# Moving the long convolution behind all gate and B units, three weight loads ahead of their stage, and B's chunk products around the first output product

## What was changed

The fourth B unit joins GS, and the second memory product moves ahead of the last gate unit, so that the convolution starts behind all of them. New places in SBUF let w_q load once the second memory product is done, w_o once the gate units are, and w_out (which keeps a place under the convolution's weights) behind the third convolution unit. A's products come right behind the convolution. B's products 0 to 3 come ahead of the first output product, and 4 to 7 behind it. The layer norm of block groups 1 to 3 (statistics, bias, norm, transposes) moves into loop steps, with groups 2 and 3 normed on ScalarE. The loads of the gate and up weights are respread over the steps. The diff, cut to its core:

```diff
-        zp = buf("zp", [128, NG, TW], BF16, 126976)
-        wo = buf("wo", [128, 8, D], BF16, 126976)
+        zp = buf("zp", [128, NG, TW], BF16, 0)
+        wqT = buf("wqT", [128, 8, D], BF16, 126976)
-        zc = buf("zc", [128, P, 512], BF16, 143616)
+        zc = buf("zc", [128, P, 512], BF16, 16640)
+        wo = buf("wo", [128, 8, D], BF16, 143616)
-        wqT = buf("wqT", [128, 8, D], BF16, 77824)
-        Bm = buf("Bm", [128, 8, D], BF16, 77824)
+        Bm = buf("Bm", [128, 8, D], BF16, 110592)
-        w_out = buf("w_out_s", [128, 8, D], BF16, 110592)
+        w_out = buf("w_out_s", [128, 8, D], BF16, 77824)
...
-              ("g", 7), ("g", 8), ("hzp",), ("g", 9), ("g", 10), ("g", 11), ("b", 1), ("g", 12), ("g", 13),
-              ("g", 14), ("g", 15), ("b", 2), ("kv", 1)]
+              ("g", 7), ("g", 8), ("hzp",), ("g", 9), ("g", 10), ("b", 1), ("g", 11), ("g", 12), ("g", 13), ("b", 2),
+              ("g", 14), ("kv", 1), ("g", 15), ("b", 3)]
...
+        NSTEP = {3: 1, 4: 2, 9: 3}
+        STATS = {0: 1, 2: 2, 6: 3}
+        NBIAS = {1: 1, 3: 2, 7: 3}
+        BMD, BMA = [0, 1, 3, 5], [2, 4, 6, 7]
...
@@ pe_program
-            z_t(0)
             z_t(1)
             for k in range(8):
                 conv(k)
                 if k + 2 < 8:
                     z_t(k + 2)
-            b_unit(3)
             for dc in range(8):
-                if dc == 1:
-                    n_t(0, 0)
-                    n_t(0, 1)
                 a_mm(dc)
-            n_t(1, 0)
-            n_t(1, 1)
+            n_t(0, 0)
+            n_t(0, 1)
+            for rc in range(4):
+                b_mm(rc)
             for s in range(19):
+                if s == 2:
+                    outproj(s)
                 if 0 <= s - 2 < NB:
                     ta(s - 2)
...
-                if s < NB:
+                if s < NB and s != 2:
                     outproj(s)
...
-                if s in (0, 1):
-                    n_t(s + 2, 0)
-                    n_t(s + 2, 1)
-                if s in (1, 2):
-                    for rc in range(4 * (s - 1), 4 * s):
+                if s == 0:
+                    for rc in range(4, 8):
                         b_mm(rc)
+                if s in NSTEP:
+                    n_t(NSTEP[s], 0)
+                    n_t(NSTEP[s], 1)
...
@@ act_program: groups 2 and 3 are normed here
+            def norm(n):
+                q.wait_ge(d_nb, n + 1)
+                for r in range(4 * n, 4 * n + 4):
+                    e.activation(out=zc[:, r, :], in_=zc[:, r, :], func=AF.Identity, scale=lns[:, 128 + r:129 + r],
+                                 bias=lns[:, 144 + r:145 + r]).then_inc(a_ln, 1)
...
@@ dve_program
             stats(0)
...
             nbias(0)
             norm(0)
-            b_mul(3, 1)
-            stats(1)
-            nbias(1)
-            norm(1)
...
-            stats(2)
-            nbias(2)
-            norm(2)
-            stats(3)
-            nbias(3)
-            norm(3)
+            bm(0)
+            bm(1)
+            bm(3)
             for s in STEPS:
...
+                if s in NBIAS:
+                    nbias(NBIAS[s])
+                if s == 1:
+                    norm(1)
+                if s == 0:
+                    stats(1)
...
+                if s in STATS and s:
+                    stats(STATS[s])
@@ pool_program
+            q.wait_ge(p_kv, 16)
+            e.dma_start(out=wqT[:], in_=wq_d).then_inc(l_wq, 16)
+            q.wait_ge(p_glu, 2 * len(GI))
+            e.dma_start(out=wo[:], in_=wo_d).then_inc(l_wo, 16)
             q.wait_ge(p_conv, 3)
-            e.dma_start(out=wqT[:], in_=wq_d).then_inc(l_wq, 16)
-            q.wait_ge(p_conv, 8)
             e.dma_start(out=w_out[:], in_=wout_d).then_inc(l_wout, 16)
-            e.dma_start(out=wo[:], in_=wo_d).then_inc(l_wo, 16)
...
-            GUL = {s: [s - 1] for s in range(1, 12)}
-            GUL.update({12: [11, 15], 13: [12, 16], 14: [13], 15: [17], 16: [14, 18]})
+            GUL = {1: [0], 2: [1], 3: [2], 4: [3], 10: [4, 5], 11: [6, 7], 12: [8, 9]}
+            GUL.update({13: [10, 11], 14: [15, 12], 15: [16, 13], 16: [17, 14, 18]})
...
@@ sp_program
             for b in range(4):
                 load(("r", b), x_d[b])
-            q.wait_ge(p_nt, 8)
+            q.wait_ge(p_A, 8)
+            load(("r", 4), x_d[4])
+            q.wait_ge(p_B, 8)
+            for b in range(5, 8):
+                load(("r", b), x_d[b])
             e.dma_start(out=G3[:], in_=gain_d[GN_XAPOST]).then_inc(l_g3, 16)
-            q.wait_ge(p_B, 8)
-            for b in range(4, 8):
-                load(("r", b), x_d[b])
```

More of the change, by code:

```diff
@@ L128, in build_program @@
         idf = buf("idf", [128, 128], F32, 200704)
-        cb = buf("cb_s", [128, 512], F32, 204800)
+        cb = buf("cb_s", [128, 512], F32, 42112)
         VT = buf("VT", [128, 8, NMEM], BF16, 206848)
-        wqT = buf("wqT", [128, 8, D], BF16, 77824)
-        Bm = buf("Bm", [128, 8, D], BF16, 77824)
+        Bm = buf("Bm", [128, 8, D], BF16, 110592)
         Am = buf("Am", [128, 8, D], BF16, 94208)
-        w_out = buf("w_out_s", [128, 8, D], BF16, 110592)
+        w_out = buf("w_out_s", [128, 8, D], BF16, 77824)
         xs = buf("xs", [128, 4, D], F32, 126976)
@@ L185, in build_program @@
         l_wk, l_wv, l_wq, l_wo, l_wout = sem("l_wk"), sem("l_wv"), sem("l_wq"), sem("l_wo"), sem("l_wout")
-        l_gu = [sem("l_gu%d" % j) for j in range(NJ)]
+        l_gu = [sem("l_gu%d" % j) for j in range(NJ // 2)]
         l_wd = [sem("l_wd%d" % j) for j in range(NJ // 2)]
@@ L207, in build_program @@
             "d_c", "d_ac", "d_h", "d_cv", "d_z", "d_wc", "d_cat", "d_ya"))
-        d_conv, d_st, d_ag, d_nb, d_ln, d_am, d_bm = (sem(n) for n in (
-            "d_conv", "d_st", "d_ag", "d_nb", "d_ln", "d_am", "d_bm"))
+        d_conv, d_st, d_ag, d_nb, d_ln, d_am, d_bm, a_ln = (sem(n) for n in (
+            "d_conv", "d_st", "d_ag", "d_nb", "d_ln", "d_am", "d_bm", "a_ln"))
         d_t, d_x, d_ha, d_max, d_rec, d_p, d_pT, d_h3, d_a = (sem(n) for n in (
             "d_t", "d_x", "d_ha", "d_max", "d_rec", "d_p", "d_pT", "d_h3", "d_a"))
-        C_ONES, C_POW, C_EPS, C_IDENT, C_HH, C_MASK, C_G2, C_ZPH, C_ZP0 = range(1, 10)
+        C_ONES, C_POW, C_EPS, C_IDENT, C_HH, C_MASK, C_G2, C_ZPH, C_ZP0, C_ZP1 = range(1, 11)
         def order(names):
@@ L243, in build_program @@
         OUTO, RS, TO, DXO = [], [], [("R", q) for q in range(6)], []
-        TO += [("z", k) for k in range(8)] + [("n", 0, 0), ("n", 0, 1), ("n", 1, 0), ("n", 1, 1)]
+        TO += [("z", k) for k in range(8)] + [("n", 0, 0), ("n", 0, 1)]
+        NSTEP = {3: 1, 4: 2, 9: 3}
+        STATS = {0: 1, 2: 2, 6: 3}
+        NBIAS = {1: 1, 3: 2, 7: 3}
+        BMD, BMA = [0, 1, 3, 5], [2, 4, 6, 7]
         for s in STEPS:
@@ L265, in build_program @@
                 TO.append(("f", s - 5))
-            if s in (0, 1):
-                TO += [("n", s + 2, 0), ("n", s + 2, 1)]
+            if s in NSTEP:
+                TO += [("n", NSTEP[s], 0), ("n", NSTEP[s], 1)]
             if 0 <= s - 3 < NB:
@@ L289, in build_program @@
                 PO.append(n)
-        PO += [("conv", k) for k in range(8)] + [("b", 3, 0), ("b", 3, 1)] + [("A", dc) for dc in range(8)]
+        PO += [("conv", k) for k in range(8)] + [("A", dc) for dc in range(8)] + [("B", rc) for rc in range(4)]
         for s in range(19):
             PO.append(("p", s) if s < NB else ("gu", 0, s - NB))
-            if s in (1, 2):
-                PO += [("B", 4 * (s - 1) + k) for k in range(4)]
+            if s == 0:
+                PO += [("B", rc) for rc in range(4, 8)]
             if 0 <= s - 2 < NB:
@@ L368, in am_done, with gu_loaded @@
         def am_done(dc):
-            return (d_am, (dc - 3) // 2) if dc in (5, 7) else (a_am, (1, 2, 3, 4, 5, 0, 6, 0)[dc])
+            return (d_am, 1) if dc == 5 else (a_am, dc + 1 if dc < 5 else dc)
+        def gu_loaded(j):
+            return l_gu[j % (NJ // 2)], 16 * (j // (NJ // 2) + 1)
         def qn(q):
@@ L515, in b_unit @@
                     held[p] = ((d_ya, 2 * c + h + 1), (d_ya, 2 * c + h + 1))
+                    if (c, h) == (3, 0):
+                        z_t(0)
             def z_t(k):
@@ L524, in conv @@
                 q.wait_ge(a_zt, k + 1)
-                q.wait_ge(d_c, C_ZP0)
+                q.wait_ge(d_c, C_ZP1 if k else C_ZP0)
                 for gg in range(8):
@@ L540, in block @@
                     c, r = 2 * h + i // 4, 4 * n + i % 4
-                    q.wait_ge(d_ln, r + 1)
+                    q.wait_ge(*((d_ln, r + 1) if n < 2 else (a_ln, r - 7)))
                     return zc[:, r, c * 128:(c + 1) * 128]
@@ L585, in b_mm @@
                 i.then_inc(p_B, 1)
-                fr = (d_bm, rc // 2 + 1) if rc % 2 else (a_bm, rc // 2 + 1)
+                fr = (d_bm, BMD.index(rc) + 1) if rc in BMD else (a_bm, BMA.index(rc) + 1)
                 held[p] = (fr, fr)
@@ L599, in scores @@
                 q.wait_ge(a_ta, i + 1)
```

(138 more changed lines are left out.)

## What the kernel has to compute

```python
h = rmsnorm(x, mix_pre_g)
b_a, c_a, v_a, glu_v, glu_g = split(h @ w_mix_in)              # five times 512 columns
y_a = b_a * causal_dwconv3(c_a * v_a)
z   = causal_dwconv31(glu_v * sigmoid(glu_g)) + conv_b_b
y_b = silu(layernorm(z))
x   = x + rmsnorm(concat(y_a, y_b) @ w_mix_out)                # output product
h   = rmsnorm(x, xa_pre_g)
p   = softmax((h @ w_q) @ k.T / 16)                            # 4 heads, 256 memory tokens
x   = x + rmsnorm((p @ v) @ w_o)
h   = rmsnorm(x, ffn_pre_g)
x   = x + rmsnorm((silu(h @ w_gate) * (h @ w_up)) @ w_down)    # hidden 2816
```

## Where the time went without the edit

| what | us |
|---|---|
| time, median of 3 runs (lowest to highest) | 908.13 (907.94 to 909.35) |
| profiled execution: its own time | 907.12 |
| its span on the slowest core | 905.6 |
| TensorE (PE) busy | 846.0 (93%) |
| VectorE (DVE) busy | 411.8 (45%) |
| ScalarE (ACT) busy | 285.5 (32%) |
| GpSimd (POOL) busy | 121.9 (13%) |
| gate matmuls (wing by hT), nearly all of 16 units | 54.9 |
| VectorE busy within 300 to 325 us | 19.84 of 25.00 |
| PE on the chain of work that ended last | 80% of the span |
| DMA on that chain | 7%, of which w_o 4% |

### Profiler output for the unedited kernel

One profiled execution on the slowest core, in us unless ns is written; L12 is line 12 of the kernel. 1 busy time (PEld: TensorE's weight loads), 2 busy tenths in 40 slices (PEclk: granted clock), 3 DMA queues, 4 the chain that ended last, 5 costly groups with the idle time before them and its releaser, 6 DMA issues.

```text
span 905.6 us, 12631 instructions; the slowest of 8 cores (898.5 to 905.6 us)
## 1 busy us (share of the span) xinstructions
PE 846.0 (93%) x4437; PEld 413.6 (46%) x4508; DVE 411.8 (45%) x535; ACT 285.5 (32%) x522; POOL 121.9 (13%) x236
## 2 busy tenths in 40 slices
PE   3688999998679999999999999999999999999996
PEld 1344454476434444444444444444444444444443
DVE  3567655848555877777522322223221332212122
ACT  2344312242665665555612201122011220111100
POOL 0045100001122332233110000000000000000000
PEclk9799999999999999999999999999999999999999
DMA  8949632009955555564999222121222111210011
GB/s 148 267 114 153 107 50 48 12 1 161 186 141 153 130 121 159 140 140 81 179 198 215 84 65 90 68 56 50 58 77 87 48 58 59 88 52 1 1 47 70
DMA packets 38142, 89.72 MB, mean 99 GB/s; under 512 B 17440, under 2 KB 19392, under 8 KB 37312
## 3 DMA queue, kind: packets, MB, share of 16 engines
q0 software_dynamic: 6912, 33.82, 23.7%
q1 hardware_dynamic: 31168, 55.09, 18.4%
HBM read 102.75 MB, written 16.81 MB: 132 GB/s over the span
## 4 chain that ended last, share of the span: by engine, by line
PE 80%; DMA 7%; ACT 4%; issue 3%; DVE 3%; POOL 2%; SPq 0%; ACTq 0%; DVEq 0%; POOLq 0%
PE pp L431 78%; DMA wo<-w_o 4%; DMA xTs<-xT 1%; PE pp L438 1%; DVE hT L948 1%; DMA winc<-w_inc 1%; ACT junk L797 1%; POOL st L1249 1%; ACT pb L840 1%; DVE mx L1213 1%; POOL acc L1261 0%; DVE acc L951 0%; ACT h2T L822 0%; ACT yb L785 0%; DVE xr L948 0%
## 5 line engine op out<-in xcount | busy, mean ns | idle before, releaser
L431 PE MATMUL pp<-h3a,wgu 128*128 128x512 bf16 x689 | 152.0, 379 | 0.8
L431 PE MATMUL pp<-wd,actb 128*128 128x512 bf16 x690 | 151.9, 379 | 0.7
L431 PE MATMUL pp<-h3b,wgu 128*128 128x512 bf16 x690 | 151.5, 379 | 0.7
L951 DVE TENSOR_TENSOR actb<-pp,sg 128x512 bf16<-128x512 f32 x88 | 60.8, 691 | 196.7 <-PE pp L431 196.4
L850 ACT ACTIVATE sg<-pp 128x512 f32<-128x512 f32 x88 | 52.5, 597 | 218.6 <-PE pp L431 217.0
L951 DVE TENSOR_TENSOR tm<-pp,G 128x1024 f32<-128x1024 f32 x48 | 58.8, 1224 | 135.6 <-ACT sgb L797 121.1
L431 PEld LDWEIGHTS pp<-h3b,wgu 128*128 128x128 bf16 x704 | 68.9, 98 | 83.0
L431 PEld LDWEIGHTS pp<-wd,actb 128*128 128x128 bf16 x704 | 68.8, 98 | 83.1
L431 PEld LDWEIGHTS pp<-h3a,wgu 128*128 128x128 bf16 x704 | 68.8, 98 | 82.3
L1244 POOL TENSOR_SCALAR st<-st 128x1 f32<-128x1 f32 x80 | 19.2, 240 | 556.7 <-ACT sgb L797 237.1
L431 PE MATMUL pp<-hT,winc 128*128 128x416 bf16 x320 | 64.1, 360 | 9.1 <-DVE hT L948 8.8
(11 more groups left out here) (114 smaller groups left out, 811.0 us busy)
## 6 DMA issues: line engine op xcount, KB each, us to landing
xr<-x SPq DMA_DIRECT2D x36, 512.0 KB, 5.6
wgu<-w_gu POOLq DMA_DIRECT2D x22, 512.0 KB, 6.3
out<-xr SPq DMA_DIRECT2D x16, 512.0 KB, 2.7
xTs<-xT SPq DMA_DIRECT2D x17, 416.0 KB, 7.1
wd<-w_dn POOLq DMA_DIRECT2D x11, 512.0 KB, 19.3
xs<-x SPq DMA_DIRECT2D x8, 512.0 KB, 7.1
x<-xr SPq DMA_DIRECT2D x8, 512.0 KB, 2.6
x<-xs SPq DMA_DIRECT2D x8, 512.0 KB, 6.4
```

Of the source, the lines that this page charges most:

```text
L431: return e.matmul(out, lhsT=lhsT, rhs=rhs, start=k == 0, stop=k == n - 1)
L951: return e.tensor_tensor(out=out, in0=in0, in1=in1, op=op)
```

## Timing with the edit

The edit cost 1.3% of the run time.

The change made the kernel slower. It took 918.88 us (lowest 918.15) against 908.04 us for the kernel before on the same chip, a ratio of 1.0127 (95% interval 1.011 to 1.0144). One of its four runs took 1003.40 us, with four cores at a granted TensorE clock of 0.87 to 0.89 of full speed; the medians in this document are over all runs of a kernel, and the ratios leave such runs out. The profiled execution took 918.29 us, with a span of 916.8 us on its slowest core; the cores lie between 909.9 and 916.8 us.

What follows compares the result with a forecast made beforehand. The three 2 MB weight loads were taken to bound the new order, w_out landing near 238.5 us. A gain of 7 us, less 1.5 us given back for statistics, led to a forecast of 902.6 us, range 896 to 908.

Steps and rivals of the forecast that it cites:

- The order up to the first output product: From w_q's issue at 191 us: last B unit ends at 201.4, first output product waits about 8 us, starts at 238.5.
- The sum: From the first output product on, with its later start, product order and less idle time: -2 + 4 - 1 + 6 = 7 us.
- the sentence that gave back 1.5 us for the statistics that move into loop steps: In the token loop: the moved statistics cost 1.5 us, since VectorE is already four fifths busy there.
- The sentence on the other side: w_out lands past 244 us, bunched loads or a late norm stall the loop: 911 us; chance of slower 0.11.

## Looking back

### Why the prediction was wrong

The prediction was 902.6 us, faster; the change measured 918.88 us against 908.04. **The main cause: block groups 1 to 3 of the layer norm were moved from ahead of the loop into its steps 3, 4 and 9, between softmaxes, and that cost about 16 us.** With these groups alone put back ahead of the first softmax, all normed on VectorE as before, and all else of the change kept, the kernel took 902.84 us. That this lies beside the forecast of 902.6 doesn't confirm the forecast, which was for a kernel with the groups in the steps.

- **The order up to the first output product was forecast right.** The last B unit was to end at 201.4 us and w_q to be issued at 191: the trace has 201.4 and 191.3. The first output product was to start at 238.5 us, held by w_out: it started at 238.77 us. It waited 10.1 us where 8 had been named, since B's first half was done at 228.7 instead of 230.5 us: the transposes ahead of it, for which 1.5 us of waiting for the norm had been named, did not wait.
- **The gain behind it was nearly there.** The sum had 7 us, by fewer products behind w_out and less idle time. The first scores started 8.2 us earlier than before, with about 3 us of transposes still owed, so some 5 us were gained by then. The kernel with the groups put back kept 4.5 us of it through the loop.
- **The step that failed is the sentence that gave back 1.5 us for the statistics that move into loop steps.** It looked at VectorE's busy share and put everything else that the moved groups need at nothing. The statistics don't show as a cost: from 225 to 480 us TensorE waits for VectorE only 1.6 us in all. The moved groups also take transposes on TensorE, the two PSUM banks that all transposes share (slots of the memory that TensorE writes to) and four silus each on ScalarE. In each of the three steps the softmax's transposes stood behind the group's, had to wait 3.2 to 3.3 us for a bank that silu had not yet emptied, and held up the scores behind them in the queue. Step 3 had a further wait of 3.0 us for ScalarE's copy of the block before. In the trace of the change the waits are 12.7 us, and the scores behind them took 5.37, 5.18 and 5.98 us instead of 3.62, 5.7 us more; the kernel before has 3.6 us of this kind, once, at its first softmax. The kernel before had the silus of all four groups behind it when ScalarE loaded the exp table at 270.9 us, its one table load from 225 to 400 us; the change has seven there, of 1.28 us each. With silu replaced by Identity in these groups, so that their table loads went, the kernel took 911.2 us, about 8 us less.
- **The wrong rival was named.** The sentence on the other side forecast 911 us by a w_out past 244 us, and added stalls from late loads or a late norm. The first product with w_out began at 238.77 us, and the loads of the gate and up weights stalled nothing: the change is 10.9 us behind at step 10 and 11.2 us at the end. Nor was the norm late: TensorE has no wait for it in this trace. The stall came from the banks and the silu behind the norm, which the sentence doesn't name.
- **Is the wait for w_out the cause?** It is worth 11 to 12 us: with seven eighths of the w_o load left out, so that w_out was there in time, the kernel took 907.5 us. But the kernel before had waits of its own in this place (8.0 and 5.3 us of idle TensorE from 225 to 275 us), they were in the forecast, and the loop lost 18.6 us in the same steps with w_out early. It isn't what turned a gain into a loss.

What is left open is how the rest of the 16 us divides between the banks and the order of ScalarE's queue. A kernel with the softmax's transposes ahead of the group's had its waits moved, from silu to the softmax's result and the copy out of the bank. It took 937.96 us, set by cores with a granted clock near 0.95; on four cores without that, the span was some 4 us shorter than in the change.

On the table loads the Trainium skill, "ScalarE: Activation LUTs", section "Rules for kernel authors", says to group transcendentals by table set and to finish one set before switching. The trace agrees: one load from 225 to 400 us before, seven after, and about 8 us less in the run that took six away.

### What to carry to other kernels

Work that is moved into a steady loop is priced on every engine and buffer that it touches: here the VectorE share was read, and the cost lay in two shared PSUM banks and in ScalarE's queue. A function of another table set between two softmaxes cost two table loads each time here, and whatever stands behind its output in TensorE's queue waits too. When a change gains in one place and loses in another, a table of start times of the same block in both traces shows where the lag climbs.

### What the hardware showed that was not expected

- A wait of about 3.2 us in the loop cost more than itself: in the change, the sixteen score matmuls behind it took 5.18 to 5.98 us instead of 3.62, with a granted clock of 0.87 from 260 to 300 us and of 0.86 from 350 to 375 us, so that part of the stretch ran at 1.2 GHz and not at 2.4. With the silu table loads away the waits in steps 4 and 9 were 1.86 and 1.85 us, the scores behind them took 3.62 us, and the clock from 350 to 375 us was 1.00; in step 3, where a wait of 3.0 us for another bank stayed just ahead, the scores still took 5.84 us. A wait of 2.14 us in the kernel before had slow scores behind it too (5.09 us).
- A table load between two ScalarE instructions cost its own 1.28 us and hardly more: in step 3 of the change the instruction ahead ended at 269.48 us, the load ran from 269.50, and the first silu began at 270.80. The Trainium skill, "ScalarE: Activation LUTs", section "What ACT_TABLE_LOAD costs", gives 1283 ns for the load, with which the trace agrees, and a drain of 1380 ns besides, which doesn't show in this trace as idle time.
